# Samples' cross-attention keys in four column groups, and samples' expert retrieval on 64 rows

### What does this kernel compute?

```python
def cross_attn(hn, mk, mv, lp):                      # 4 heads of 512, 256 memory tokens
    q = (hn @ lp['w_xq']).reshape(bsz, T, X_HEADS, X_HEAD_DIM)
    s = einsum('bthd,bmhd->bhtm', q, mk) * (X_HEAD_DIM ** -0.5)
    p = softmax(s, axis=-1)
    o = einsum('bhtm,bmhd->bthd', p, mv).reshape(bsz, T, D_MODEL)
    return o @ lp['w_xo']

def peer_ffn(xb):                                    # 8 heads, 2 x 128 keys, 16 of 16384 experts a head
    q = (xb @ w_pq).reshape(n, 8, 2, 128)
    s1, s2 = q[:, :, 0] @ k1.T, q[:, :, 1] @ k2.T
    t1, i1 = top_k(s1, 16); t2, i2 = top_k(s2, 16)
    cand = t1[..., :, None] + t2[..., None, :]       # 256 pairs a head
    top, pos = top_k(cand, 16); eidx = (i1 * 128 + i2)[pos]; g = softmax(top)
    a = gelu(einsum('thkd,td->thk', u_tab[eidx], xb))
    return einsum('thk,thkd->td', g * a, v_tab[eidx])
```

### Which lines change?

Part one: every key block of the samples goes to TensorE. A tile's eight products go to four column groups of bank 3, group d taking block d of either head, so that a row's score ends up as four partial sums on rows r, 32+r, 64+r and 96+r. ScalarE copies the bank to `XK`, one product with `sum4` adds the four groups into bank 0, and the softmax reads from there. Each unit takes two tiles. VectorE's copy of the last head's output stands behind the samples' softmax.

Part two: the samples' block has 64 rows, head times 8 plus sample, and one head's worth of work a row. ScalarE first lays the samples' queries out as 128 by 64 (`QS`), two products with the two key sets give the 64 rows. To spread experts to 128 partitions, four small copies by TensorE put experts 0 to 7 of each row on partitions 0 to 63 and 8 to 15 on 64 to 127, and `sel8`, `selT8` replace `sel`, `selT`.

```diff
 def sample_keys(j):
-                    pe.wait_ge(S("qx"), 4)
+                    pe.wait_ge(S("qx"), 6)
                 s = arrived(pe, "mk", j)
-                for t in range(4):
-                    pe.matmul(bank[3][0:32, 0:MEM], lhsT=QX[half][:, t, 32 * b:32 * b + 32],
-                              rhs=ring[:, s * D + t * 256:s * D + (t + 1) * 256], start=(j == 0 and t == 0), stop=False)
-                if j:
-                    sample_sums(j - 1)
-            def sample_sums(j):
-                r = j // 2 * XH + j % 2 * 2 + 1
-                pe.wait_ge(S("xs_acc"), 4 * (j + 1))
-                pe.matmul(bank[3][0:32, 0:MEM], lhsT=cc("column", 31 - r, 32), rhs=XACC[j % 2], start=False,
-                          stop=(j == 15)).then_inc(S("mk_used"), 1)
+                for hh in range(2):
+                    for d in range(4):
+                        t = 4 * hh + d
+                        mm = pe.matmul(bank[3][32 * d:32 * d + 32, 0:MEM], lhsT=QX[half][:, t, 32 * b:32 * b + 32],
+                                       rhs=ring[:, s * D + t * 256:s * D + (t + 1) * 256],
+                                       start=(j == 0 and hh == 0), stop=(j == 15 and hh == 1), tile_position=(0, 32 * d))
+                mm.then_inc(S("mk_used"), 1)
...
-                sample_keys(u)
+                sample_keys(2 * u)
+                sample_keys(2 * u + 1)
...
-            for j in range(8, 16):
-                sample_keys(j)
-                if j == 8:
-                    values(3)
-            sample_sums(15)
+            pe.wait_ge(S("xs_k"), 1)
+            pe.wait_ge(S("x_e"), 8)
+            pe.matmul(bank[0][0:32, 0:MEM], lhsT=cc("sum4"), rhs=XK, start=True, stop=True).then_inc(S("xs_sum"), 1)
+            values(3)
...
 def dve_cross(dve):
-                dve_sample_dots(dve, u)
             outputs(2)
-            dve_sample_dots(dve, 8)
-            outputs(3)
-            for j in range(9, 16):
-                dve_sample_dots(dve, j)
...
+            outputs(3)
 def act_cross(act):
+            act.wait_ge(S("mk_used"), 16)
+            act.activation(XK, bank[3][:, 0:MEM], ACT.Copy).then_inc(S("xs_k"), 1)
             keep(7)
...
-        RETRIEVAL.append((2, 0, PH, LAST * marks(2)[2], x_t[:, D:2 * D], x_t[:, 0:D]))
+        RETRIEVAL.append((2, 0, 1, LAST * marks(2)[2], x_t[:, D:D + 256], x_t[:, 0:256]))
+        def pe_samples_keys(pe):
+            pe.wait_ge(S("sco_act"), PARTS + 4)
+            pe.wait_ge(S("qs"), 1)
+            for c in range(2):
+                mm = pe.matmul(bank[0][0:PH * TS, c * PK:(c + 1) * PK], lhsT=QS[:, c * PH * TS:(c + 1) * PH * TS],
+                               rhs=KEYS[:, c, :], start=True, stop=True)
+            mm.then_inc(S("sco_pe"), 1)
 def pe_samples_experts(pe):
-            pe.matmul(bank[4][:, 0:P], lhsT=cc("sel", rows=TS), rhs=IA[0:TS, :], start=True, stop=True)
-            pe.matmul(bank[5][:, 0:P], lhsT=cc("sel", rows=TS), rhs=WGT[2][0:TS, :], start=True, stop=True)\
-                .then_inc(S("ex_pe"), 1)
+            for n, src in enumerate((IA, WGT[2])):
+                for half in range(2):
+                    r = slice(64 * half, 64 * half + 64)
+                    mm = pe.matmul(bank[4 + n][r, 0:PH], lhsT=ident[0:64, 0:64], rhs=src[0:64, PH * half:PH * half + PH],
+                                   start=True, stop=True, tile_position=(0, 64 * half))
+            mm.then_inc(S("ex_pe"), 1)
```

More of the change, by code:

```diff
@@ L51 @@
 for _name, _n in (("ident", P), ("ones", P), ("d0", P), ("d1", TP), ("cb", QB * TP), ("mc", QB * 16), ("ds", PAST + 1),
-                  ("dcs", NC), ("t", TP), ("sel", P), ("selT", TS), ("kmask", 16), ("selk", P), ("kvm", KV), ("iota", 16), ("column", 63), ("pidx", 1),
-                  ("half_pi", 1), ("eps", 1)):
+                  ("dcs", NC), ("t", TP), ("sel", P), ("selT", TS), ("kmask", 16), ("selk", P), ("kvm", KV), ("iota", 16), ("pidx", 1),
+                  ("half_pi", 1), ("eps", 1), ("sum4", 32), ("sel8", P), ("selT8", TS)):
     C[_name] = (sum(n for _, n in C.values()), _n)
@@ L86, in constants @@
     put("selT", (p[:, None] // 16 == np.arange(TS)[None]))
+    put("sel8", (p[None] % TS == np.arange(TS)[:, None]))
+    put("selT8", (p[:, None] % TS == np.arange(TS)[None]))
+    put("sum4", (p[:, None] % 32 == np.arange(32)[None]))
     put("kmask", (p[:, None] % 16 == np.arange(16)[None]))
@@ L90, in constants @@
     put("iota", np.tile(np.arange(16), (P, 1)))
-    put("column", np.tile(np.arange(63) == 31, (P, 1)))
     put("pidx", p[:, None])
@@ L1369, in dve_sample_xq @@
             dve.wait_ge(S("qx"), 2)
-            for h in (0, 2):
-                dve.tensor_copy(QX[h // 2][:, 0:4, h::36], XQ[:, 4 * h:4 * h + 4, TP:NT])\
+            for h in range(XH):
+                dve.tensor_copy(QX[h // 2][:, 4 * (h % 2):4 * (h % 2) + 4, h::36], XQ[:, 4 * h:4 * h + 4, TP:NT])\
                     .then_inc(S("qx"), 1)
[L1374 to L1390, removed]
+        XK = x_t[:, 0:MEM]
         def dve_clear(dve):
@@ L1418, in dve_cross @@
                     outputs(u // 2 - 2)
-                dve_sample_dots(dve, u)
             outputs(2)
-            dve_sample_dots(dve, 8)
-            outputs(3)
-            for j in range(9, 16):
-                dve_sample_dots(dve, j)
             do = Counted(dve, S("xs_dve"))
-            dve.wait_ge(S("mk_used"), 16)
-            do(dve.tensor_reduce(small[0:32, 0:1], bank[3][0:32, 0:MEM], AXX, ALU.max))
+            dve.wait_ge(S("xs_sum"), 1)
+            do(dve.tensor_reduce(small[0:32, 0:1], bank[0][0:32, 0:MEM], AXX, ALU.max))
             do.wait()
@@ L1452, in act_cross @@
                     keep(u - 1)
+            act.wait_ge(S("mk_used"), 16)
+            act.activation(XK, bank[3][:, 0:MEM], ACT.Copy).then_inc(S("xs_k"), 1)
             keep(7)
             act.wait_ge(S("xs_dve"), 2)
-            act.activation(XSP, bank[3][0:32, 0:MEM], ACT.Exp, scale=XSCALE, bias=small[0:32, 3:4],
+            act.activation(XSP, bank[0][0:32, 0:MEM], ACT.Exp, scale=XSCALE, bias=small[0:32, 3:4],
                            accum_out=small[0:32, 6:7]).then_inc(S("xs_act"), 1)
@@ L1556, in build @@
         BLOCKS = (P, P, TS)
+        ROWS = (P, P, PH * TS)
         HN = [mv_n[:, 0:D], mv_n[:, D:2 * D], b_st[:, :]]
@@ L1679, in act_queries @@
             act_scores(act, 3)
+            act.activation(QS.rearrange("p (c h t) -> p c h t", c=2, h=PH),
+                           XQ[:, :, TP:NT].rearrange("p (h c) t -> p c h t", c=2), ACT.Copy).then_inc(S("qs"), 1)
         def act_scores(act, q):
@@ L1703, in act_keys, with act_samples_keys @@
                 act.activation(x_t[0:n, lo + q * 512:lo + (q + 1) * 512], bank[q][0:n, :], ACT.Copy).then_inc(S("sco_act"), 1)
+        def act_samples_keys(act):
+            act.wait_ge(S("sco_pe"), 9)
+            act.activation(x_t[0:PH * TS, D:D + 256], bank[0][0:PH * TS, 0:256], ACT.Copy).then_inc(S("sco_act"), 1)
         def dve_sixteen(do, n, src, work, groups, width, val, ix):
@@ L1817, in pe_samples_expand @@
             for q in range(4):
-                mm = pe.matmul(bank[4 + q][:, :], lhsT=cc("sel", rows=TS), rhs=XN[2][0:TS, q * 512:(q + 1) * 512],
+                mm = pe.matmul(bank[4 + q][:, :], lhsT=cc("sel8", rows=TS), rhs=XN[2][0:TS, q * 512:(q + 1) * 512],
                                start=True, stop=True)
@@ L1837, in dve_samples_experts @@
             dve.wait_ge(S("ex_pe"), 2)
-            mask = cc("kmask").unsqueeze(1).to_broadcast([P, PH, 16])
-            for n, out in enumerate((EXF, WS)):
-                if n:
-                    do.wait()
-                do(dve.tensor_tensor(EXPW.rearrange("p (h k) -> p h k", h=PH),
-                                     bank[4 + n][:, 0:P].rearrange("p (h k) -> p h k", h=PH), mask, ALU.mult))
-                do.wait()
-                do(dve.tensor_reduce(out, EXPW.rearrange("p (h k) -> p h k", h=PH), AXX, ALU.add))
-            do(dve.tensor_scalar(EXF, EXF, MAGIC, None, ALU.add))
+            do(dve.tensor_copy(WS, bank[5][:, 0:PH]))
+            do(dve.tensor_scalar(EXF, bank[4][:, 0:PH], MAGIC, None, ALU.add))
             do.wait()
@@ L2070, in pe_samples_sums @@
             for q in range(4):
-                pe.matmul(bank[q][0:TS, :], lhsT=cc("selT"), rhs=ACC_S[:, q * 512:(q + 1) * 512],
+                pe.matmul(bank[q][0:TS, :], lhsT=cc("selT8"), rhs=ACC_S[:, q * 512:(q + 1) * 512],
                           start=True, stop=True).then_inc(S("sum_pe"), 1)
@@ L2132, in _ @@
             pe_samples_expand(pe)
-            pe_keys(pe, 2)
+            pe_samples_keys(pe)
             pe_sums0(pe)
```

34 lines of the change are left out of this document (16 added, 18 removed).

### What does the profiler show before the change?

How to read it: one execution, slowest core, us unless ns; L and a number is a source line. 1 busy time by engine, 2 the same in 40 slices (tenths; PEclk the granted TensorE clock), 3 DMA queues, 4 the chain that set the end, 5 groups by cost and what they waited for, 6 DMA issues and landing times.

```text
span 2714.4 us, 23155 instructions
## 1 busy us (share of the span) xinstructions
PE 2041.5 (75%) x7513; PEld 1284.2 (47%) x7513; DVE 1407.4 (52%) x2520; ACT 291.1 (11%) x736; POOL 1033.9 (38%) x1039
## 2 busy tenths in 40 slices
PE   8999999767889999799950000777777667778776
PEld 6887777545658786288840000222223222233222
DVE  4104656557431104113599999566657674455444
ACT  1001111123310001002010000000000000011000
POOL 2004665453110000000148887554553464445442
PEclk9999999767989999899985555999999989999999
DMA  8433333142234444943669999999999889999997
GB/s 339 142 136 148 109 109 120 40 141 61 80 122 143 153 141 169 374 151 125 273 268 410 428 427 415 427 427 427 427 427 387 371 345 428 427 427 427 427 427 338
DMA packets 107290, 757.94 MB, mean 279 GB/s; under 512 B 12952, under 2 KB 12984, under 8 KB 17800
## 3 DMA queue, kind: packets, MB, share of 16 engines
q0 software_dynamic: 82720, 582.35, 51.8%
q1 hardware_dynamic: 24496, 174.66, 17.4%
HBM read 748.67 MB, written 12.48 MB: 280 GB/s over the span
## 4 chain that ended last, share of the span: by engine, by line
PE 46%; DMA 30%; DVE 13%; issue 7%; POOL 2%; ACT 1%; DVEq 0%; POOLq 0%; SPq 0%; ACTq 0%
PE bank L335 15%; DMA sb_mk_t<-in_peer_v,sb_z_t 13%; DMA sb_m_t<-in_peer_v,sb_z_t 10%; PE bank L2011 6%; PE bank L324 6%; PE bank L670 4%; PE bank L663 4%; DMA sb_mk_t<-in_peer_u,sb_z_t 3%; DVE sb_ring L1970 2%; DMA sb_ring<-in_peer_u,sb_z_t 2%; PE bank L1660 1%; DMA sb_ring<-in_mem_v 1%; PE bank L546 1%; PE bank L611 1%; PE bank L1174 1%
## 5 line engine op out<-in xcount | busy, mean ns | idle before, releaser
L2011 PE MATMUL bank<-sb_ring,sb_con 128*128 128x512 f32 x800 | 382.1, 623 | 429.3 <-DMA sb_ring<-in_peer_v,sb_z_t 424.1
L2011 PEld LDWEIGHTS bank<-sb_ring,sb_con 128*128 128x128 f32 x800 | 149.4, 196 | 660.8 <-issue 491.3
L1878 POOL DMA_INDIRECT sb_ring<-in_peer_u,sb_z_t x124 | 209.5, 1690 | 132.3 <-DVE sb_ring L1979 44.8
L2011 PE MATMUL bank<-sb_m_t,sb_con 128*128 128x512 f32 x400 | 186.3, 609 | 58.3 <-DMA sb_m_t<-in_peer_v,sb_z_t 58.3
L335 PE MATMUL bank<-sb_x_t,sb_ring 128*128 128x264 f32 x1024 | 228.2, 386 | 0.0
L2011 PE MATMUL bank<-sb_mk_t,sb_con 128*128 128x512 f32 x400 | 184.7, 604 | 56.9 <-DMA sb_mk_t<-in_peer_v,sb_z_t 56.9
L1878 POOL DMA_INDIRECT sb_ring<-in_peer_v,sb_z_t x132 | 148.0, 1121 | 176.0 <-PE bank L2011 144.1
L335 PEld LDWEIGHTS bank<-sb_x_t,sb_ring 128*128 128x128 f32 x1024 | 194.6, 190 | 33.3
L1979 DVE SCALAR_TENSOR_TENSOR sb_ring<-sb_ring,sb_y_t 128x2048 f32<-128x2048 f32 x64 | 146.1, 2291 | 107.2 <-DMA sb_ring<-in_peer_u,sb_z_t 106.3
L335 PE MATMUL bank<-sb_y_t,sb_ring 128*128 128x264 f32 x768 | 171.2, 386 | 0.0
L1997 ACT ACTIVATE sb_con<-sb_con,sb_h_t 128x128 f32<-128x128 f32 x196 | 77.8, 401 | 858.2 <-PE bank L2011 857.6
(11 more groups left out here) (431 smaller groups left out, 3191.4 us busy)
## 6 DMA issues: line engine op xcount, KB each, us to landing
sb_ring<-in_w_z SPq DMA_DIRECT2D x28, 1024.0 KB, 4.8
sb_ring<-in_w_xk SPq DMA_DIRECT2D x16, 1024.0 KB, 4.9
sb_ring<-in_w_xv SPq DMA_DIRECT2D x16, 1024.0 KB, 5.1
sb_ring<-in_w_out SPq DMA_DIRECT2D x16, 1024.0 KB, 4.8
sb_ring<-in_w_xq SPq DMA_DIRECT2D x16, 1024.0 KB, 4.7
sb_ring<-in_mem_k SPq DMA_DIRECT2D x16, 1024.0 KB, 4.8
sb_ring<-in_mem_v SPq DMA_DIRECT2D x16, 1024.0 KB, 7.9
sb_ring<-in_w_xo SPq DMA_DIRECT2D x16, 1024.0 KB, 4.8
```

The source lines that it names most:

```text
L1878: pool.indirect_dma_start(SLOT[slot], None, A[table], bass.IndirectOffsetOnAxis(IXS[half][:, k:k + 1], 0))\
L2011: mm = pe.matmul(bank[b0 + q][:, :], lhsT=DIAG[j], rhs=SLOT[k][:, q * 512:(q + 1) * 512], start=start, stop=stop)
```

### How fast was the old version?

| | us |
|---|---|
| median of three runs | 2719.11 |
| lowest and highest run | 2716.29, 2720.0 |
| the profiled execution | 2716.22 |
| its span, first to last instruction | 2714.4 |
| mean granted TensorE clock in it | 0.907 |

### Did it help?

New time over old: 0.9843, so faster.

The changed kernel takes 2676.27 us (median of 4 runs, 2674.91 to 2679.75) against 2719.56 (4 runs, 2716.29 to 2722.31): ratio 0.9843, 95% interval 0.9826 to 0.986. That is 43 us faster where the sum had 53: inside the range of 2652 to 2682, 12 us above the forecast of 2664 and above the forecast's own bounds of 2657 to 2670. The step that failed is one that the sum had priced at 0.1 us.

The account below looks back on a forecast made before the run. TensorE, then value tile transfers, bound the cross-attention; the transfer rate bounds the gathers, held by VectorE at the samples' retrieval. 2716.2 minus 26.1, plus 1.0, minus 28.1, plus 0.1 gave 2663.1, forecast as 2664 us, range 2652 to 2682.

Parts of the forecast that it names:

- forecast's own bounds: Whole kernel: the main forecast, given 74%, was to lie between 2657 and 2670 us.
- late tiles: Rival, cross-attention: key tiles 3.3 us apart, fifth value tile 7.9 us on its way, gain 18; 2672 us, 12%.
- Part 1: Cross-attention: samples' key products move to TensorE, next gemm starts at 1117.9 instead of 1143.97 us, 26.1 us gained.
- the sign above 410: Cross-attention's value part: the new profile would still show it full, at above 410 GB/s.
- The clock: Gemm behind the value tiles: TensorE's clock may rise late, costing at most 2.4 us; 1.0 taken.
- Part 2: Samples' expert retrieval on 64 rows: shorter VectorE blocks no longer hold the gathers, 28.1 us gained.
- the three blocks: VectorE's keys, candidates and experts blocks in the samples' retrieval: 2.7, 3.0 and 5.5 us, all hidden by queued gathers.
- the rival that the gathers are not held by VectorE: Samples' retrieval: 352 GB/s is another limit and Part 2 gives nothing; 2692 us, 4%.
- The dips: Gathers at the samples' retrieval, 2080 to 2240 us: 352 instead of 427 GB/s, a loss of 28.1 us to be regained.
- The constants: Load of the constants: 105 more columns, 54 KB, cost 0.1 us at 427 GB/s.
- above, nothing more: Upper bound of Part 2: no gain beyond 28.1 us, the gathers' rate being 427 GB/s to either side.
- no window under 425 GB/s: Sign for Part 2: no window of the gathers falls below 425 GB/s until the end.

Follow-up runs that it names:

- b4_one_group: The changed kernel with all eight products of a key tile in one column group instead of four: 2716.80 us.
- c3_one_tile: b1_place with the order of the kernel before, one key tile a unit and the fourth prompt value product after the ninth; four column groups stay: 2678.00 us.
- b1_place: The changed kernel with the constants' tile 25 columns longer on chip, so tiles behind it lie modulo 512 B as in the kernel before: 2668.75 us.
- a4_rows_only: The kernel before with only the samples' retrieval on 64 rows; cross-attention as it was: 2712.02 us, ratio 0.998.
- c4_pad: b1_place with 24 small unused reductions on VectorE in front of the samples' key block: 2677.22 us.
- a1_before: The kernel before, unchanged, profiled again on the chip of the other runs in its group: 2724.33 us.
- a2_after: The changed kernel run once more without edits, on the same chip as a1_before: 2680.68 us, ratio 0.9862.

### Why was the prediction right, and where it was 12 us off?

The measured 2676 us lie outside the forecast's own bounds. They are inside the range because it was drawn wide enough for late tiles, and late key tiles did not come (2.0 us of waits against 2.5 taken). That the range held is luck in this respect.

**Part 1, the mechanism and the chain: right.** Counted from the first scores, the third value product ends at 44.9 us (forecast 45.0), value tiles start at 50.9 (51.2), the fifth tile is used at 57.05 (57.1). The eight products of a tile beside each other, VectorE out of the path and 2.0 us of waits for key tiles (taken: 2.5) are all as said. One sign was missed: the value part ran at 388 GB/s, not above 410. Its first four tiles were on chip and used at once, and the DMA engines moved nothing from 1079.89 to 1082.00, as all four slots were full. The sum's own chain had this gap; the sign above 410 did not follow from it. b4_one_group and c3_one_tile show that both the groups and the order were needed. The gain is 23.2 us instead of 26.1. The two terms that were too small lie at the end: the last eleven value tiles took 28.8 instead of 27.1 us (one interval of 3.96, the others near 2.48), and from the last tile to the gemm it was 3.97 instead of 2.7, because the granted clock was still at its lower level (1.2 GHz): the last tile's products took 1.94 us instead of 1.06, and each pair of transposes 0.64 to 0.69 instead of 0.44.

**The clock: right in kind, the size is not the change's.** I took 1.0; the profile lost 3.0 between the gemm and the pq gemm (30.03 against 28.72, and 7.13 against 5.46 at the 48 transposes). But the kernel before, run again, lost as much:

```profile
1145.40 29.90 PE L324 MATMUL bank<-sb_y_t,sb_ring 128*128 128x264 f32 x128 [0.41 <-issue]
```

This stretch took 122.43 us in seven of the fourteen profiles and 124.9 to 125.9 in the others, of both kinds of kernel. The granted clock was back at 2.4 GHz before the gemm in the seven, and 2.4 us or more behind its start in the others. So the loss does not need the change. But it goes with the ring's place: with the ring at a multiple of 256 B six of seven profiles took the shorter time, b1_place among them, and with another place six of seven the longer. Whether the slower tiles bring it about, no run settles. The 2 us by which the profile of the changed kernel reaches its first scores earlier lie ahead of the change: over all profiles that start lies between 1027.58 and 1032.54.

**Part 2, the three blocks: right.** 2.78, 3.05 and 5.42 us against 2.7, 3.0 and 5.5, all hidden; the rival that the gathers are not held by VectorE is out, by a4_rows_only and c4_pad. The dips gave 27.4 us between a1_before and a2_after, 28.5 between a1_before and b1_place, for 28.1 in the sum. Some 2 us of it are lost again at the very end: in profiles without dips the last 0.35 MB take 4.3 to 5.0 us, in those with dips 1.4 to 2.7. That some of the DMA engines fall behind and no dip lets them catch up is my reading, not shown.

**The constants: the step that failed.** "The constants grow by 105 columns, 54 KB, at 427 GB/s 0.1 us" counted the load and not the place. And "above, nothing more, as the rate is already 427 to either side" took the rate of the gathers for a constant of the chip. The test was written down, no window under 425 GB/s, and it failed by 1 GB/s over 1,200 us. Moving the tiles back, and nothing else, gives 2668.75 us: 7.5 below the changed kernel's first median, 11.9 below its second. The interval of its ratio still overlaps the first one's (0.9832 against 0.9826) and lies clear of the second's; the steady 427 against 424 GB/s is what shows the gain. Against the forecast of 2664 the rest is 5 us. The cross-attention of b1_place (88.94 us where the sum makes it 86.9) and the end of the gathers have some 2 us of it each, by single profiles. The term should have been bounded from the side of a loss too, by what a longer tile does to every tile behind it.

### What carries over to other kernels?

When a change makes a tile longer that stands ahead of others on chip, look at where the tiles behind it come to lie: here the place modulo 256 B of the tiles that the gathers write was worth up to 18 us of 2720, and could be restored with two lines. When a kernel is bound by its transfers, check the rate in a stretch that the change does not touch before adding up the stretches that it does. And halves of a change tested apart need the same places of the tiles as the whole, or they measure the places too.

### What did the runs show of the hardware that I had not expected?

Packets of 8 KB took 309 ns each, almost without exception, when the ring began at a multiple of 256 B, and mostly 309 to 321 ns, 312 to 314 in the mean, at four other places; the gathers fell from 427 to between 424 and 421 GB/s. Matmuls in four column groups with 32 columns each ran 3.9 times as fast as in one (0.89 against 3.47 us for eight products). And the same stretch of one program took 122.43 us in one execution and 125.28 in another (the kernel before): the granted clock came back to 2.4 GHz 3.5 us before the gemm's start in the first, and 2.4 us behind it in the second, after TensorE had waited for tiles in both.
